# Two transformer blocks on one core: finer steps in the three-branch mixer, constants in norm waits, earlier first statistics, split last bank

## What was changed

It has four parts, in the programs of TensorE, ScalarE and VectorE together.

1. The mixer: the filler yields after half a block (24 matmuls), the two filler lists are one, and the products of filler and chain take PSUM banks of pools of their own (3 and 5). The decays of GLA and of the forgetting attention become a chain of their own ahead of retention, with their own buffer. The softmax of the forgetting attention no longer subtracts the maximum in an operation of its own: the exponential takes it as a bias and sums up in the same instruction.
2. Matmuls of constants (`keep_busy`), whose output nobody reads, stand between the transposes of the first and the second token half at each norm, at the ends of `down0` also ahead of the first, and behind the last at the two sites without a norm.
3. x's first statistics are taken after the second of the 16 modulation loads, and the first three weight loads are rounded between the first norm's features.
4. The fourth bank of a sum (512 columns) is two banks of 256 columns, except in `f2d0` and `f2d1`.

```diff
+def sum_pieces(sec):
+    last = [(1, 1, 0, 512)] if sec.startswith("f2d") else [(1, 1, 0, 256), (1, 1, 256, 512)]
+    return [(0, 0, 0, 512), (0, 1, 0, 512), (1, 0, 0, 512)] + last
...
+def drive_one(decays, retention, gla, fox, filler, finished):
+    until(filler, finished, "rk0")
+    weave(decays, filler, finished)
+    until(filler, finished, "rk2")
+    weave(retention, filler, finished)
+    until(filler, finished, "gk0")
+    weave(gla, filler, finished)
+    until(filler, finished, "fk2")
+    weave(fox, filler, finished)
+    until(filler, finished, "all")
...
+FILL_ONE = [("small", 0), ("rk", 0), ("rk", 2), ("rv", "tokens"), ("rg", 0), ("rg", 2), ("gq", 0), ("gk", 0),
+            ("gv", "tokens"), ("gg", 0), ("gg", 2), ("fq", 0), ("fq", 2), ("fk", 0), ("fk", 2), ("fv", "tokens")]
+FILL_ONE += [("mg", m) for m in range(0, 24, 2)]
...
+            def keep_busy(bank, n):
+                for _ in range(n):
+                    pe.matmul(bank[:, 3 * P:4 * P], B("ident"), B("ones"), start=True, stop=True)
...
             def site(sec, between=None):
                 plain = sec in ("down1", "pg0")
                 banks = [take(("turn", sec, i), V, "h" if plain else "y32", sec, 2 * i + 1) for i in range(4)]
+                if sec.startswith("down") and not plain:
+                    keep_busy(banks[3], 12)
                 for t in range(TT):
...
                     if t == 0 and between is not None:
                         between()
+                    elif t == 0 and not plain and sec != "start":
+                        keep_busy(banks[3], 14 if sec in GATED else 8)
+                if plain:
+                    keep_busy(psum[bank_of[("acc", sec, 1, 1) if sec == "pg0" else ("acc", sec, 1, 1, 0)]], 12)
...
             def filling_one(l):      # TensorE
-                for name, m, done in FILL_ONE:
+                for name, m in FILL_ONE:
+                    sec = f"{name}{l}"
                     if m == "tokens":
-                        project_tokens(f"{name}{l}", h_pair, 4)
-                    else:
-                        project(f"{name}{l}", h_pair, KD, range(m, m + (1 if name == "small" else 2)), S, f"{name}{l}")
-                    if name != "small":
-                        yield done
+                        yield from token_steps(sec, h_pair, 4, pool="fill")
+                        continue
+                    t = take((sec, m), S, sec, m, pool="fill")
+                    n = 1 if name == "small" else 2
+                    for j in range(n):
+                        for k in range(KD):
+                            end = (sec, m) if k == KD - 1 and j == n - 1 else ()
+                            tile(sec, k, m + j, halves(t)[:, j, :], h_pair, k == 0, k == KD - 1, *end)
+                        yield f"{name}{m}" if j == n - 1 else None
...
+            def spreads(sec, t, a, b):      # VectorE
+                step = 256 if t else 512
+                for c in range(a, b, step):
+                    dve.wait_ge(*V.newest())
+                    dve.bn_stats(norm.bn[t][:, c // step, :], x_tok[:, t, c:c + step]).then_inc(*V("bn", sec, t))
...
                 for k in range(KD + 1):      # VectorE, features of a norm
+                    if sec == "start" and k in (3, 5):
+                        cut_weights({3: 2, 5: 3}[k])
...
-            cut_weights(-1)
+            take_load()
+            take_load()
+            dve.wait_ge(s_x, 16)
+            for t in range(TT):
+                spreads("start", t, 0, D)
+                spread_of("start", t)
+            take_load()
+            for t in range(TT):
+                root_of("start", t)
+            cut_weights(1)
             dve.wait_ge(s_in, 32)
-            dve.wait_ge(s_x, 16)
             modulated(0, 0, 16)
```

More of the change, by code:

```diff
@@ L498, in build @@
         one.t_a, one.t_b, one.t_c = ar.get(1024), ar.get(1024), ar.get(1536)
-        one.rows, one.rows2, one.small = ar.get(T), ar.get(T), ar.get(64)
+        one.rows, one.rows2, one.small, one.decay = ar.get(T), ar.get(T), ar.get(64), ar.get(2, T)
+        assert ar.at <= WORK - D
         kw_next = work[:, one_start:one_start + 3 * 512].rearrange("p (n a t) -> p n a t", n=3, a=2)
@@ L510, in build @@
         one.sel = heads_of(C1("sel"))
+        one.E = [one.t_b[:, 0:512], one.t_a]
+        one.stat = [[one.small[:, 16 + 8 * it + 4 * i:20 + 8 * it + 4 * i] for i in range(2)] for it in range(TT)]
         ab = Views()
@@ L568, in build @@
             HEAD_NORM["fq", l] = one.fq, heads_of(one.t_b), one.t_c, one.sel
[L569 removed]
+            HEAD_NORM["fk", l] = one.fk, heads_of(one.t_a), one.t_c[:, 2 * T:3 * T], one.sel
         for half in range(2):
@@ L589, in tensor @@
             users, seen = [None] * 8, [-1]
-            pools, turn = {"all": range(8), "fill": range(3), "chain": range(3, 8), "rows": range(4), "end": range(4, 8)}, {}
+            pools, turn = {"all": range(8), "fill": range(3), "chain": range(3, 8), "rows": range(5), "end": range(5, 8)}, {}
             def take(key, signal, *freed, at=None, pool="all"):
@@ L643, in project_tokens, with token_steps @@
             def project_tokens(sec, pair, n):
-                ts = [take((sec, t), S, sec, t) for t in range(TT)]
+                for _ in token_steps(sec, pair, n):
+                    pass
+            def token_steps(sec, pair, n, pool="all"):
+                ts = [take((sec, t), S, sec, t, pool=pool) for t in range(TT)]
                 for k in range(KD):
@@ L694, in row_steps @@
                     pe.wait_ge(*operand(k))
-                    for t in range(TT):
-                        for n in range(2):
-                            products(k, t, n)
+                    for piece in sum_pieces(sec):
+                        products(k, *piece)
                     yield
[L699 to L704, removed]
+                for t, n, a, b in sum_pieces(sec):
+                    for k in range(main, nk):
+                        if t == 0 and n == 0:
+                            pe.wait_ge(*operand(k))
+                        products(k, t, n, a, b)
             def turn_tokens(sec, t, n, banks, src):
@@ L774, in softmax_turned, with decays @@
+            def decays(l):
+                t = take(("gla_z", l), V, "gla_z", l, pool="chain")
+                pe.wait_ge(s_tab, TABLES[f"one{l}"])
+                pe.wait_ge(*S[f"small{l}", 0])
+                for j in range(2):
+                    mm = pe.matmul(halves(t)[:, j, :], one.wa2[32:48, j * P:(j + 1) * P], one.rows[32:48, :],
+                                   start=True, stop=True)
+                mm.then_inc(*M("gla_z", l))
                 yield
                 yield
-                Ev = E[:, 0:heads * P * (it + 1)].rearrange("p (h w) -> p h w", h=heads)
@@ L777, in softmax_turned @@
[L777 to L783, removed]
-                    yield
@@ L786, in filling_one, with branch_norm @@
-            def filling_one(l):
-                for name, m, done in FILL_ONE:
-                    if m == "tokens":
-                        project_tokens(f"{name}{l}", h_pair, 4)
-                    else:
-                        project(f"{name}{l}", h_pair, KD, range(m, m + (1 if name == "small" else 2)), S, f"{name}{l}")
-                    if name != "small":
-                        yield done
+                yield
+            def branch_norm(tag):
+                norm_sum(tag, "chain")
+                yield
+                yield
+                for h in range(0, 4, 2):
+                    spread(tag, h, "chain")
+                    yield
@@ L805, in retention @@
                 for h in range(4):
-                    t = take(("ret_s", l, h), V, "ret_s", l, h)
+                    t = take(("ret_s", l, h), V, "ret_s", l, h, pool="chain")
                     pe.matmul(t[:, 0:T], one.rk[:, h, 0:P], one.rq[:, h, :], start=True, stop=True)
@@ L813, in retention @@
                 pe.wait_ge(*S[f"rv{l}", 1])
-                values(("ret_v", l), 4, lambda h, t: one.rv[:, t, h * P:(h + 1) * P], one.sc, S, "ret_o", l)
+                values(("ret_v", l), 4, lambda h, t: one.rv[:, t, h * P:(h + 1) * P], one.sc, S, "ret_o", l, pool="chain")
                 yield
@@ L818, in retention @@
                 for h in range(0, 4, 2):
-                    t = take(("ret_c", l, h), S, "ret_c", l, h)
+                    t = take(("ret_c", l, h), S, "ret_c", l, h, pool="chain")
                     pe.matmul(t[:, :], B("center"), o[:, h:h + 2, :].rearrange("p a t -> p (a t)"), start=True,
@@ L822, in retention, with gla @@
                 yield
-                yield from head_norm(("ret", l))
-                for h in range(0, 4, 2):
-                    spread(("ret", l), h)
+                yield from branch_norm(("ret", l))
+            def gla(l):
                 yield
[L828 to L834, removed]
                 yield
@@ L839, in gla @@
                     j, lo = h // 2, (h % 2) * 64
```

(186 more changed lines are left out.)

315 lines of the change are left out of this document (107 added, 208 removed).

## The program it belongs to

```python
# first block, each of 2 layers: modulated norm, three branches, gates, then a convolved FFN
h = modulate(rms_norm(x, norm1_g), shift1, scale1)        # shift, scale, gate = silu(c) @ w_ada + b_ada
rq, rk, rv, rg, gq, gk, gv, lr, gg, fq, fk, fv, ff = split(h @ w_in)
ret = head_group_norm(retention(rotary(rq), rotary(rk), rv)) * silu(rg)
g   = head_norm(gla(gq, gk, gv, log_sigmoid(lr @ w_gla_a2 + b_gla_a) / 16)) * silu(gg)
fo  = forgetting_attention(head_norm(fq), head_norm(fk), fv, log_sigmoid(ff + b_fox_f))
mix = sum(sigmoid(h @ w_mg + b_mg)[n] * (branch[n] @ w_br[n]) for n in range(3))
x   = x + gate1 * (mix @ w_o)
x   = x + gate2 * (conv_gated_ffn(modulate(rms_norm(x, norm2_g), shift2, scale2)) @ w_down)
# second block, each of 2 layers: swiglu FFN, a mixer, swiglu FFN (each with layer_norm), an embedding gate
```

## Baseline

| what | us |
|---|---|
| median of 3 runs (2417.82 to 2419.23) | 2418.24 |
| the profiled execution's own time | 2420.21 |
| its span | 2418.1 |
| TensorE (PE) busy | 2228.4, 92% |
| VectorE (DVE) busy | 1519.8, 63% |
| ScalarE (ACT) busy | 1156.6, 48% |
| mean granted TensorE clock | 0.949 of full |

### Its profile

How to read it: one execution, slowest core, us unless ns; L and a number is a source line. 1 busy time by engine, 2 the same in 40 slices (tenths; PEclk the granted TensorE clock), 3 DMA queues, 4 the chain that set the end, 5 groups by cost and what they waited for, 6 DMA issues and landing times.

```text
span 2418.1 us, 36974 instructions
## 1 busy us (share of the span) xinstructions
PE 2228.4 (92%) x15006; PEld 2040.6 (84%) x15006; DVE 1519.8 (63%) x1998; ACT 1156.6 (48%) x1494; POOL 11.0 (0%) x24
## 2 busy tenths in 40 slices
PE   2988989999897989999999989999999899989998
PEld 1977988997786888998998879986998889869986
DVE  6755658775765648775555777546654776467545
ACT  2453535554444544654443575444544654445443
POOL 0000000000000000000000000000000000000000
PEclk9998989999998889999999999999999989899998
DMA  7754634775563445565555445552655322135560
GB/s 279 259 180 138 204 107 165 245 232 192 212 229 137 167 139 192 168 194 187 193 185 172 157 148 189 184 190 88 237 186 175 122 93 71 36 105 205 184 190 36
DMA packets 109912, 409.28 MB, mean 169 GB/s; under 512 B 12304, under 2 KB 12304, under 8 KB 108208
## 3 DMA queue, kind: packets, MB, share of 16 engines
q1 hardware_dynamic: 107568, 392.22, 48.3%
q0 software_dynamic: 2176, 14.71, 1.7%
HBM read 405.83 MB, written 1.05 MB: 168 GB/s over the span
## 4 chain that ended last, share of the span: by engine, by line
PE 79%; DVE 12%; ACT 5%; issue 3%; DMA 1%; DVEq 0%; SPq 0%; ACTq 0%
PE psum L611 16%; PE psum L612 16%; PE psum L613 16%; PE psum L684 6%; PE psum L685 6%; PE psum L686 6%; ACT work L1229 2%; DVE cut_lo L1804 2%; DVE work L1761 2%; DVE work L1772 2%; PE psum L1027 1%; DVE work L1768 1%; ACT cut_hi L1238 1%; PE psum L656 1%; PE psum L658 1%
## 5 line engine op out<-in xcount | busy, mean ns | idle before, releaser
L1804 DVE TENSOR_TENSOR cut_lo<-raw,cut_hi 128x1024 fp32r<-128x1024 f32 x649 | 779.9, 1222 | 463.0 <-ACT cut_hi L1238 461.7
L611 PE MATMUL psum<-h_hi,cut_hi 128*128 128x256 f32 x3328 | 971.5, 292 | 47.8 <-DVE cut_lo L1804 42.0
L612 PE MATMUL psum<-h_lo,cut_hi 128*128 128x256 f32 x3328 | 961.3, 289 | 0.0
L613 PE MATMUL psum<-h_hi,cut_lo 128*128 128x256 f32 x3328 | 960.0, 288 | 0.0
L1238 ACT ACTIVATE cut_hi<-raw 128x1024 fp32r<-128x1024 f32 x649 | 664.8, 1053 | 460.5 <-PE psum L613 242.6
L611 PEld LDWEIGHTS psum<-h_hi,cut_hi 128*128 128x128 f32 x3328 | 658.2, 198 | 62.2 <-issue 50.5
L612 PEld LDWEIGHTS psum<-h_lo,cut_hi 128*128 128x128 f32 x3328 | 658.2, 198 | 1.4 <-issue 1.4
L613 PEld LDWEIGHTS psum<-h_hi,cut_lo 128*128 128x128 f32 x3328 | 657.0, 197 | 0.0
L684 PE MATMUL psum<-cut_hi,g_hi 128*128 128x512 f32 x656 | 259.6, 396 | 5.1 <-DVE cut_lo L1804 2.9
L685 PE MATMUL psum<-cut_lo,g_hi 128*128 128x512 f32 x656 | 258.3, 394 | 0.0
L686 PE MATMUL psum<-cut_hi,g_lo 128*128 128x512 f32 x656 | 258.1, 393 | 0.0
(11 more groups left out here) (167 smaller groups left out, 1857.0 us busy)
## 6 DMA issues: line engine op xcount, KB each, us to landing
raw<-in_stream SPq DMA_DIRECT2D x745, 512.0 KB, 4.3
work<-in_ln_rows POOLq DMA_DIRECT2D x6, 1024.0 KB, 5.3
work<-in_tab POOLq DMA_DIRECT2D x2, 1664.0 KB, 7.2
work<-in_tabc POOLq DMA_DIRECT2D x1, 1088.0 KB, 5.4
x_tok<-in_x POOLq DMA_DIRECT2D x1, 1024.0 KB, 10.0
work<-in_taba POOLq DMA_DIRECT2D x1, 1024.0 KB, 4.9
out<-x_tok SPq DMA_DIRECT2D x1, 1024.0 KB, 3.9
work<-in_c_row SPq DMA_DIRECT2D x1, 512.0 KB, 3.9
```

The lines of the kernel that those rows point to most:

```text
L611: pe.matmul(out, hi, pair[0][:, k, :], start=first, stop=False)
L612: pe.matmul(out, hi, pair[1][:, k, :], start=False, stop=False)
L613: third = pe.matmul(out, lo, pair[0][:, k, :], start=False, stop=last)
L1804: dve.tensor_tensor(cut_lo[slot_of[n]], raw[s % RAW_SLOTS][:, :, :], cut_hi[slot_of[n]].bitcast(F32), ALU.subtract).then_inc(*LO(n))
```

## Timing with the edit

Run time went down by 1.4%.

The changed kernel takes 2382.9 us, median of 4 runs (2379.4 to 2388.6), beside 2418.5 us of the kernel before, measured with it (2417.8 to 2419.2). The ratio is 0.9855, its 95% interval 0.9841 to 0.9868. The forecast was 2338 us, between 2308 and 2372.

A forecast was written before the change was run, and what follows sets the result against it. TensorE, 92% busy, was taken to bound the kernel. Mixers 50 us, constants at norms 18 us, split last bank 5 us and start 7 us sum to 80 us: 2338 us predicted, between 2308 and 2372 us.

The forecast's parts named there:

- 50 us from the mixers: Mixers of both layers: half blocks and one list leave filler beside every step, 25 us a layer, 50 us for two.
- 7 us at the start: Start, between last modulation and first feature (8.3 us): statistics cost VectorE about 4 us, earlier, but weights ready sooner, 7 us.
- 18 us from constants at the norms: At the norms: constants fill a wait and hold the clock for part, 1.5 us at each of some twelve sites.
- 5 us from the split last bank: Tails of sums: two pieces take off half an addition and half a statistic, about 0.5 us at ten sites.
- The reading of the mixer: Layer 0, 150 to 240 us: TensorE loses 31 us to idle time and half clock; most of both goes.
- strongest way to a slower kernel: Mixers: chain steps outlast half blocks; norms: constants delay second transposes about 3 us at twelve sites; some 2440 us, slower 0.02.

## Looking back

### Why the prediction was wrong

**The main cause.** The prediction added up four terms: 50 us from the mixers, 7 us at the start, 18 us from constants at the norms, 5 us from the split last bank, 80 us in all. Measured were 36. Two steps failed: the split, by its sign, and the constants, whose 18 us no run shows. With the fourth bank of every sum left whole and everything else as changed the kernel took 2350.3 us and not 2382.9, so the split costs 33 us where 5 us of gain were forecast; alone in the kernel before it made 2453.3 us of 2420.4. The split is thus the main cause: 38 of the 44 us that were missed. The constants are up to another 18, and mixers and start together gave 9 us more than forecast.

**How the split costs.** A sum in five pieces takes five PSUM banks, and TensorE hands its eight banks out in turn. In the convolved FFN the fifth falls on the bank of a row of gates, which ScalarE empties only behind the whole last block. TensorE stood still for 12.3 us ahead of the sum's first product in layer 0 and for 5.5 us in layer 1, and worked at half clock behind it (0.50 from 517 to 521 us). The window behind the wait in layer 0, then the timeline of layer 1:

```profile
517.00:521.00 4.00, 3.66 (x9) 2.92 (x10) 0.36 (x3) 0.60 (x1) 0.00 (x0) 0.50 0.37 113
```

```profile
1054.70 1.29 ACT L1271 ACTIVATE work<-psum 128x512 f32<-128x512 f32 x2
1055.62 0.29 PEld L711 LDWEIGHTS psum<-cut_hi,g_hi 128*128 128x128 f32 x1 [5.65 <-ACT work L1271]
1055.66 0.77 PE L711 MATMUL psum<-cut_hi,g_hi 128*128 128x512 f32 x1 [5.48 <-DVE g_lo L1808]
```

That this bank is the cause was shown by a move of ScalarE's two copies ahead of the last block, with nothing else altered: the waits became 3.2 us and none, and the kernel took 2366.4 us. With whole sums at these two places alone it took 2362.0. The Trainium skill (PSUM — Partial Sum Buffer, Specifications (TRN2)) gives eight banks of 512 fp32 values a partition; the program's eight buffers of 512 columns are all of that, and no run here tries a ninth.

**What the term left out.** The term counted the operations that get shorter at the tail of a sum, half an addition and half a statistic at each of ten sites, and neither the bank that the new piece needs nor who empties it. Eight sums are split, not ten. The tail itself was sized wrongly as well: the term supposes that VectorE takes the first half while TensorE still multiplies the second. At the norm of down0 in the changed kernel TensorE's last product ends at 581.9 us, and VectorE comes to the last bank only at 587.5:

```profile
581.66 0.28 PE L713 MATMUL psum<-cut_hi,g_lo 128*128 128x256 f32 x1
...
585.05 0.69 DVE L1808 TENSOR_TENSOR work<-psum,work 128x512 f32<-128x512 f32 x1
585.77 0.69 DVE L1808 TENSOR_TENSOR x_tok<-x_tok,work 128x512 f32<-128x512 f32 x1
586.50 0.89 DVE L1935 BATCH_NORM_STATS2 stats<-x_tok 128x6 f32<-128x256 f32 x2
587.52 0.42 DVE L1808 TENSOR_TENSOR work<-psum,work 128x256 f32<-128x256 f32 x1
587.98 0.42 DVE L1808 TENSOR_TENSOR x_tok<-x_tok,work 128x256 f32<-128x256 f32 x1
...
589.00 0.42 DVE L1808 TENSOR_TENSOR work<-psum,work 128x256 f32<-128x256 f32 x1
...
592.71 1.20 DVE L1815 TENSOR_SCALAR work<-psum,col,mod 128x256 f32<-128x256 f32 x2 [1.29 <-PE psum L735]
```

These are lines of the changed kernel's timeline (start, duration, instruction). Nothing is left to overlap, and two operations of 256 columns take 0.84 us where one of 512 takes 0.69: the distance from the end of the last product to the first feature grew from 9.8 us in the kernel before to 10.8 us. The Trainium skill (VectorE: DVE Perf Modes, The TRN2 errata — SBUF-src ops pay a fixed extra latency per instruction) says that a VectorE operation that reads SBUF pays a fixed cost, and gives (N+151)/0.96 ns for an fp32 addition of N elements; worked out that is 0.69 us for 512 and 0.42 us for 256, an estimate by that page. The additions to `x_tok` above agree with it, 0.69 us for 512 columns and 0.42 for 256, and so do the products that read PSUM.

**The constants.** The prediction put 1.5 us at each of twelve norms on them; the program has them at nine places, two of which are not norms. Without them the changed kernel took 2379.0 us and not 2382.9 (ratios to before 0.9836 and 0.9855, overlapping), and with whole sums 2353.4 and not 2350.3 (0.9727 and 0.9714, overlapping): no effect that the runs can tell. 18 us are out, a few microseconds either way are not. By the stages of the traces of the two kernels with whole sums four feed-forward stages are 1.6 to 2.6 us shorter with constants and two other stages 1.5 and 1.9 us longer. The mistake was to take every norm for the same. Behind down0 TensorE had nothing between 590.3 us, the end of the constants and of the first transposes, and 592.2, and again a gap ahead of 594.8; the mean clock is 0.65 in the microsecond from 593 and 0.50 behind it, so the products that followed ran at 1.2 GHz all the same. The constants put off the fall of the clock, and did not spare the slow products. The timeline, with the idle time of TensorE in brackets:

```profile
592.23 1.62 PE L735 MATMUL psum<-base,work 128*128 128x128 f32 x8 [1.97 <-ACT work L1271]
...
594.79 0.55 PE L632 MATMUL psum<-h_hi,cut_hi 128*128 128x256 f32 x1 [0.93 <-DVE h_lo L1808]
```

**What was right.** The reading of the mixer: with filler beside every step TensorE's idle time and half clock went in the stretch from 150 to 240 us (its three windows show it busy throughout, at 1.00), and the two mixers gave 33.7 and 23.4 us by their stages, where 25 each were forecast. How near a single mixer comes to 25 is partly luck: in the traces of six kernels with the finer mixer a mixer gave between 23 and 34 us, and where it gave least its gates ran at a lower granted clock (last section). The start gave 8.1 us where 7 were forecast, by weights that were ready earlier, as forecast; the first feature came no sooner (42.3 and 41.1 us). With the mixers and the start alone the kernel took 2353.4 us beside 2419.3, 65.9 us less; 57 were forecast for them. The prediction's strongest way to a slower kernel was that chain steps outlast the half blocks. They did not, except early: a stretch of projections (`rv` of layer 0) took 22.0 us and not 12.2, with TensorE 5.1 us without weights, since the decays' chain now stands before ScalarE and VectorE come to them.

The sum of what was measured comes out: 66 us from mixers and start, less 33 us for the split, is 33 us of the 36; the constants make 3 us more by one comparison and 4 us less by the other.

**What stays open.** Of the split's 33 us about 21 were given back by whole sums in the two convolved FFNs (22 by the stages of that trace); some 3 us lie at three other norms by their stages. The rest could not be told from the changes of the clock in the mixers, which moved the same program by up to 10 us from run to run. The split's products cost little by themselves: from start to start two of 256 columns take 240 ns where one of 512 takes 231 (medians in the changed kernel's trace), some 3 us by estimate over its 360 pairs. Which parts of the finer mixer (half blocks, one list, pools, decays, softmax) brought its gain was not run apart. The last mixer was 5.9 us longer in the changed kernel's trace, but between 254.2 and 259.1 us in the traces of six other kernels, with the split and without, so this isn't put down to a part of the change.

### What to carry to other kernels

Before a tile is split, count the banks: the new piece takes its turn in the ring of buffers, and what it costs is set by who empties the buffer that it falls on, and by where that engine's program does so, which can be a whole block later. A shorter tail can pay only where the consuming engine waits for the producer; at the norm of down0 it was already 5.6 us behind, and two small operations just cost more than one. Test each part of a combined change alone: here two parts gained 66 us, and a part meant as a small gain took half of that away.

### What the runs showed of the hardware

The releaser that the profile names can be a bystander: at the product, 12.3 and 13.1 us were put down to an operation of VectorE that TensorE's program never waits for. The weight load of the same product had the right engine: 12.47 and 13.30 us, put down to ScalarE. Where the two rows of one wait differ, the program's own waits decide, here in the order of the banks.

The same instructions ran at two clocks in one execution. Windows of the changed kernel over the same steps of the forgetting attention and its gates, in layer 0 and in layer 1:

```profile
218.00:248.00 30.00, 30.00 (x209) 26.45 (x209) 16.45 (x23) 14.66 (x27) 0.00 (x0) 1.00 0.38 127
762.00:792.00 30.00, 30.00 (x156) 26.78 (x156) 12.77 (x18) 8.97 (x18) 0.00 (x0) 0.72 0.37 127
```

TensorE is busy in both, yet its granted clock is 1.00 in one and 0.72 in the other, with 209 and 156 matmuls. The three gate blocks from here on took 32.6 and 43.0 us. In the kernel with whole sums it was layer 0 that fell to 0.72, and in the kernel with the gate rows copied earlier neither was so slow. What decides between the two isn't known from these runs. It is worth some 10 us a mixer, as much as the runs of one kernel lie apart (9.2 us for the changed kernel, 4 to 22 us for the others), so differences of a few microseconds between two of these kernels were not read as effects.
